# A two-layer decoder trunk on one core: each quarter of the memory tokens is transposed and multiplied at once, and two later steps move by one chunk

## The chip, the core and the metric

The kernel runs on one core of a Trainium2 chip. The time is device microseconds (us) for one execution; the time before is the median of three runs. The trace comes from one profiled execution, and its times count from the start of its span. Engines are named as in the profile: PE (TensorE; its weight loads are PEld), DVE (VectorE), ACT (ScalarE), POOL (GpSimd) and SP (SyncE, which here only issues transfers).

## The reference

`x` and `mem` are 256 tokens of 2048 numbers. Two layers follow one another; each ends in a cross-attention into the memory tokens. The part around the change is the start of layer 0's cross-attention, the keys and values of the normalized memory:

```python
def rms_norm(x, g):
    xf = x.astype(jnp.float32)
    y = xf * lax.rsqrt(jnp.mean(xf * xf, axis=-1, keepdims=True) + EPS)
    return (y * g.astype(jnp.float32)).astype(x.dtype)
...
for l in range(DEPTH):
    h = rms_norm(x, norm_mix_g[l])
    ...
    hx = rms_norm(x, norm_xa_g[l])
    hm = rms_norm(mem, norm_mem_g[l])
    x = x + cross_attention(hx, hm, xa_wq[l], xa_wkv[l], xa_wo[l])
```

where `cross_attention` begins with `k, v = jnp.split(m @ wkv, 2, axis=-1)`. The keys and values of layer 0 depend on the memory alone, so the kernel computes them first, before anything that needs `x`.

## The kernel before

**Chunks and pieces.** All weight matrices are streamed in chunks of 256 columns; there are 136 chunks, numbered in the order of the program (the first 16, from `C_KV0`, are the memory's keys and values of layer 0). A chunk is cut into four pieces (`NP`) of 512 rows each. A piece of weights goes through three stations: SP loads 512 KB into `raw[:, p]`; ACT writes a rounded copy to `wpair` (`split_hi`, line 541); DVE writes the rest, raw minus rounded, beside it (`split_lo`, line 780). PE then multiplies (`piece`, lines 258 and 260): eight pairs of matmuls, one of 512 columns and one of 256, since the other operand (`ypair` or `xpair`) is kept as such a pair too. `raw` and `wpair` have one buffer for each of the four pieces, so a buffer is refilled for the next chunk once the piece of this chunk is done with it.

**The order of the work.** There is no scheduler. Each engine runs a list written out by hand, in its own order, and waits on counting semaphores: PE waits for `lo_ready` (a split piece) and, in chunk 0, for `ypair_ready` (transposed memory); ACT's split waits for the load and for `piece_done`. `slot(c)` on ACT and DVE splits the four pieces of chunk c + 1, with other steps hooked in after a piece or, as `END`, ahead of the last split.

**The memory.** It arrives in four quarters of 512 columns (`load_memory`), interleaved with the four pieces of chunk 0. PE transposes it (`transposes`, line 280) in eight batches of four transposes, two batches to a quarter, into the banks `ps[:, 4 + b % 4]`; ACT scales each batch into the rounded half of `ypair` (`transposed_mem`, line 574, two instructions a batch), DVE writes the other half (`transposed_lo`, line 827). Before the change PE issues the transposes of all quarters first, and then the four pieces of chunk 0; ACT and DVE split piece 0 first, then treat all eight batches, then split pieces 1 to 3.

**The memory sums.** The normalization of the memory is applied after the product. ACT sums the squares (`squares`, line 559), DVE puts the sums on a diagonal (`diagonal`, line 819), PE spreads them with two small matmuls (`spread_sums`, line 289), and then come DVE's `rs_step` (lines 808, 809 and 811) with ACT's root (`rs_root`, line 553) between. Only then can DVE take a chunk's product out of PSUM and scale it (`keys`: `take` at line 799, then line 835). PE's chunk c + 2 uses the same two PSUM banks as chunk c, so its first piece waits for that `take`, by `evac_done`. Before the change the sums are spread after the third piece of chunk 0.

**The x transposes.** `x` is loaded whole after chunk 1's pieces; PE transposes it in two halves, in chunks 1 and 2, and ACT (`transposed_x`) and DVE write `xT` and `xpair`.

Of the kernel before, what the change touches and what calls it, by code (L numbers as in the profile page):

```python
# [33 lines left out]
NP = 4  # L34
# [37 lines left out]
def build(nc, x, mem, params, consts, inv_count, pool_w, w_in_even, w_out_even, w_in_odd, w_out_odd,  # L72
          xa_wq, xa_wkv, xa_wo, out, stop=None):
    with ExitStack() as ctx:
# [9 lines left out]
        xpair = sb("xpair", [P, KT, 2, S], F32R)  # L84
# [3 lines left out]
        xv = sb("xv", [P, 2, D])  # L88
# [155 lines left out]
        def _(pe):  # L244
# [19 lines left out]
            def chunk(c, parity, operand, mode, ready=None, hooks=()):  # L264
                for p in range(NP):
                    piece(c, parity, p, operand, mode, ready)
                    for at, work in hooks:
                        if at == p:
                            work()

            def transposes(src, batches, landed, free):

                for b in batches:
                    landed(b)
                    if b >= 4:
                        pe.wait_ge(free[0], free[1] + b - 3)
                    for kk in range(2):
                        for r in range(2):
                            k = 2 * b + kk
                            last = tr(ps[:, 4 + b % 4, kk * S + r * P:kk * S + (r + 1) * P],  # L280
                                      src[:, r, k * P:(k + 1) * P], ident)
                    last.then_inc(s["tr_done"], 1)
# [75 lines left out]
            def xq_stage(c0, base, x_ready, n_stats):  # L358
# [6 lines left out]
            pe.nop().then_inc(piece_done, 4)  # L365
            pe.wait_ge(ident_in, 32)

            transposes(xv, range(8), lambda b: pe.wait_ge(mem_in[b // 2], 16), (ypair_ready, 0))
            chunk(0, 0, ypair, "T", (ypair_ready, 0), ((2, lambda: (
                pe.wait_ge(const_in, 16),  # L370
                spread_sums(1, (ypair_ready, 8)))),))
            chunk(1, 1, ypair, "T", hooks=((1, lambda: (
                pe.wait_ge(x_in, 16),
                pe.wait_ge(s["rs_raw"], 1),
                transposes(x_nat, range(0, 4), lambda b: None, None))),))
            chunk(2, 0, ypair, "T", hooks=((1, lambda: transposes(x_nat, range(4, 8), lambda b: None, (xpair_ready, 0))),))
            chunk(3, 1, ypair, "T")
            kv(C_KV0, first=2)

            for c in range(C_POOL, C_GATE):  # L380
# [154 lines left out]
        def _(act):  # L535
            fn = nc.scalar.activation

            def split_hi(c, p):
                act.wait_ge(raw_in[p], c * 16 + 16)
                act.wait_ge(piece_done, c * 4 + (p + 1))  # L540
                fn(wpair[:, KP * p:KP * (p + 1), 0, :], raw[:, p], ACT.Copy).then_inc(hi_ready, 1)  # L541

            def slot(c, steps=(), convert=True):
                for p in range(NP):
                    if convert:
                        split_hi(c + 1, p)
                    for at, work in steps:
                        if at == p:
                            work()

            def rs_root(n, dst=rs):
                act.wait_ge(s["rs_raw"], n)
                fn(dst[:, :], dst[:, :], ACT.Sqrt).then_inc(s["rs_root"], 1)

            def squares(n, src, sums):
                for r in range(2):
                    if n + r:
                        act.wait_ge(s["squares_done"], n + r)
                    fn(junk, src[:, r, :], ACT.Square, accum_out=sums[:, r:r + 1]).then_inc(s["squares_done"], 1)

            def transposed_x(batches):
                for b in batches:
                    act.wait_ge(s["tr_done"], 8 + b + 1)
                    fn(xT[:, 2 * b:2 * b + 2, :], ps[:, 4 + b % 4, :].rearrange("p (a b) -> p a b", a=2), ACT.Copy)
                    for kk in range(2):
                        last = fn(xpair[:, 2 * b + kk, 0, :], ps[:, 4 + b % 4, kk * S:(kk + 1) * S], ACT.Copy,
                                  scale=prm("mix0", 2 * b + kk, 1))
                    last.then_inc(s["tr_hi"], 1)

            def transposed_mem(gain, tr0):  # L570
                for b in range(8):
                    act.wait_ge(s["tr_done"], tr0 + b + 1)
                    for kk in range(2):
                        last = fn(ypair[:, 2 * b + kk, 0, :], ps[:, 4 + b % 4, kk * S:(kk + 1) * S], ACT.Copy,
                                  scale=prm(gain, 2 * b + kk, 1))
                    last.then_inc(s["tr_hi"], 1)
# [50 lines left out]

            act.wait_ge(s["eps_ready"], 1)
            act.wait_ge(ident_in, 32)
            split_hi(0, 0)  # L630
            transposed_mem("mem0", 0)
            for p in range(1, NP):
                split_hi(0, p)
            squares(0, xv, mem_ss)
            slot(0, ((3, lambda: rs_root(1, mrs)),))

            def bounds():
                act.wait_ge(s["lb_a"], 2)
                fn(lb_t0, lb_t0, ACT.Exp)
                fn(lb_t1, lb_t1, ACT.Exp).then_inc(s["lb_b"], 1)  # L640

            slot(1, ((2, lambda: transposed_x(range(0, 4))),))
            slot(2, ((2, lambda: transposed_x(range(4, 8))), (3, lambda: squares(2, x_nat, x_ss))))
            slot(3)
            with act.Fori(2, C_POOL // 2, 1) as it:
                for j in range(2):
                    slot(it * 2 + j)
# [125 lines left out]
        def _(dve):  # L773
# [3 lines left out]
            def split_lo(c, p):  # L777
                dve.wait_ge(hi_ready, c * 4 + (p + 1))
                kp = slice(KP * p, KP * (p + 1))
                v.tensor_tensor(wpair[:, kp, 1, :], raw[:, p], wpair[:, kp, 0, :].bitcast(F32),  # L780
                                ALU.subtract).then_inc(lo_ready, 1)

            def slot(c, steps=(), convert=True):


                for p in range(NP):
                    for at, work in steps:
                        if at == END and p == NP - 1:
                            work()
                    if convert:  # L790
                        split_lo(c + 1, p)
                    for at, work in steps:
                        if at == p:
                            work()
# [8 lines left out]
            def rs_step(n, dst=rs, sums=None):  # L803

                dve.wait_ge(s["stats_done"], n)
                width = S if sums is not None else S + 2
                if sums is not None:
                    v.tensor_scalar(dst[:, S:S + 2], sums, 1.0 / D, EPS, ALU.mult, ALU.add)
                v.tensor_scalar(dst[:, 0:width], ps[:, 7, 0:width], 1.0 / D, EPS, ALU.mult, ALU.add).then_inc(s["rs_raw"], 1)
                dve.wait_ge(s["rs_root"], n)  # L810
                v.reciprocal(dst[:, :], dst[:, :]).then_inc(s["rs_ready"], 1)
                dve.wait_ge(s["rs_ready"], n)

            def diagonal(n, sums):
                dve.wait_ge(s["squares_done"], 2 * n)
                if n > 1:
                    dve.wait_ge(s["stats_done"], n - 1)
                for r in range(2):
                    last = v.tensor_scalar(diag[:, r, :], ident, sums[:, r:r + 1], None, ALU.mult)
                last.then_inc(s["diag_ready"], 1)  # L820

            def transposed_lo(dst, gain, hi0, done, batches=range(8)):
                for b in batches:
                    dve.wait_ge(s["tr_hi"], hi0 + b + 1)
                    for kk in range(2):
                        k = 2 * b + kk
                        last = v.scalar_tensor_tensor(dst[:, k, 1, :], ps[:, 4 + b % 4, kk * S:(kk + 1) * S],
                                                      prm(gain, k, 1), dst[:, k, 0, :].bitcast(F32),
                                                      ALU.mult, ALU.subtract)
                    last.then_inc(done, 1)  # L830

            def keys(c0, it, j):
                def work():
                    take(it * 2 + (c0 + j), j, tmp[:, j])
                    v.tensor_tensor(xkT[:, bass.ds(it * 4 + 2 * j, 2), :], tmp[:, j], mrs_row2, ALU.mult).then_inc(s["mem_keys"], 1)
                return work
# [81 lines left out]
            v.nop().then_inc(lo_ready, 4)  # L918
            v.nop().then_inc(evac_done, 2)
            dve.wait_ge(ident_in, 32)  # L920
            split_lo(0, 0)
            transposed_lo(ypair, "mem0", 0, ypair_ready)
            for p in range(1, NP):
                split_lo(0, p)
            diagonal(1, mem_ss)
            slot(0, ((3, lambda: rs_step(1, mrs, mem_ss)), (3, keys(0, 0, 0))))
            slot(1, ((2, lambda: transposed_lo(xpair, "mix0", 8, xpair_ready, range(0, 4))), (END, keys(0, 0, 1))))
            slot(2, ((2, lambda: transposed_lo(xpair, "mix0", 8, xpair_ready, range(4, 8))), (END, keys(0, 1, 0))))
            slot(3, ((END, keys(0, 1, 1)),))

            v.tensor_tensor(lb, prm("bound0"), prm("bound1"), ALU.max).then_inc(s["lb_a"], 1)
            dve.wait_ge(s["lb_a"], 1)
# [363 lines left out]
```

## Time and profile before

| What | Value |
|---|---|
| Median of three runs | 1722.16 us (1721.86 to 1722.63) |
| Span of the profiled execution | 1714.9 us |
| PE busy in the span | 1690.7 us (99%) |
| DVE, ACT, POOL busy | 1111.8, 778.0, 265.3 us |
| Chain that ended last, PE's share | 97% |

The page gives the span from the first to the last instruction and no separate time of the profiled execution; the median of the runs is 7.26 us above that span. A busy PE is not always PE at its full pace: the same instruction can take twice as long at the lower of its two clocks.

### The profile page before, as it was taken

The numbers are of one execution on the slowest core, as the hardware profiler recorded it, in microseconds if no ns is written. First come the engines' busy times: TensorE is split into PE (matmuls) and PEld (weight loads), VectorE is DVE, ScalarE is ACT, GpSimd is POOL, SyncE is SP. The second block draws the span as 40 slices with busy tenths as digits, with TensorE's granted clock in tenths as the row PEclk, the third lists the DMA queues.
The fourth block names the chain that finished last, engine by engine and source line by source line (L and its number), as shares of the span: only waits on it lengthen the run. The fifth ranks groups of instructions, "written<-read, shape, count | busy, mean of one in ns | idle before, by whom it ended". The sixth has DMA issues, their size and how long they took to land.

```text
span 1714.9 us, 26652 instructions
## 1 busy us (share of the span) xinstructions
PE 1690.7 (99%) x9668; PEld 1470.7 (86%) x9668; DVE 1111.8 (65%) x1141; ACT 778.0 (45%) x891; POOL 265.3 (15%) x169
## 2 busy tenths in 40 slices
PE   7999999999999999999999999999999999999998
PEld 6888888888888888888888888888888888888887
DVE  5766697777785665556765666666666666665554
ACT  6633434455454344344533345544554544444332
POOL 0000050110114520045100000000000005600164
PEclk9999999999999999999999999999999999999999
DMA  8566755554554554447566565555555555554353
GB/s 286 184 187 188 229 180 171 164 160 146 158 161 148 188 180 130 152 135 244 161 189 190 185 195 168 155 176 175 171 171 169 169 164 176 181 167 151 119 189 110
DMA packets 291924, 296.65 MB, mean 173 GB/s; under 512 B 8992, under 2 KB 288800, under 8 KB 291616
## 3 DMA queue, kind: packets, MB, share of 16 engines
q1 hardware_dynamic: 291872, 295.94, 55.1%
q8 instruction: 34, 0.56, 0.1%
q14 instruction: 18, 0.15, 0.0%
HBM read 293.81 MB, written 2.10 MB: 173 GB/s over the span
## 4 chain that ended last, share of the span: by engine, by line
PE 97%; DVE 1%; DMA 1%; ACT 0%; SPq 0%; issue 0%; DVEq 0%; ACTq 0%
PE ps L258 59%; PE ps L260 30%; PE ps L350 2%; PE ps L333 2%; PE ps L412 1%; PE ps L440 1%; DMA xv<-mem 1%; DVE wpair L780 0%; PE ps L481 0%; PE ps L472 0%; PE ps L491 0%; PE ps L391 0%; PE ps L280 0%; PE ps L342 0%; PE ps L437 0%; DVE tmp L799 0%
## 5 line engine op out<-in xcount | busy, mean ns | idle before, releaser
L780 DVE TENSOR_TENSOR wpair<-raw,wpair 128x1024 fp32r<-128x1024 f32 x544 | 711.0, 1320 | 380.6 <-ACT wpair L541 372.9
L541 ACT ACTIVATE wpair<-raw 128x1024 fp32r<-128x1024 f32 x544 | 571.6, 1058 | 727.0 <-PE ps L260 718.1
L258 PE MATMUL ps<-xpair,wpair 128*128 128x512 f32 x1920 | 684.7, 400 | 0.0
L258 PE MATMUL ps<-ypair,wpair 128*128 128x512 f32 x1536 | 539.6, 396 | 4.8 <-DVE ypair L867 3.0
L260 PE MATMUL ps<-xpair,wpair 128*128 128x256 f32 x1920 | 536.9, 280 | 0.0
L258 PEld LDWEIGHTS ps<-xpair,wpair 128*128 128x128 f32 x1920 | 360.5, 188 | 85.8 <-issue 1.7
L260 PE MATMUL ps<-ypair,wpair 128*128 128x256 f32 x1536 | 428.6, 279 | 0.0
L260 PEld LDWEIGHTS ps<-xpair,wpair 128*128 128x128 f32 x1920 | 362.2, 189 | 2.1 <-issue 1.7
L258 PEld LDWEIGHTS ps<-ypair,wpair 128*128 128x128 f32 x1536 | 288.4, 188 | 73.8 <-issue 6.0
L260 PEld LDWEIGHTS ps<-ypair,wpair 128*128 128x128 f32 x1536 | 289.7, 189 | 0.3 <-issue 0.2
L799 DVE TENSOR_REDUCE tmp<-ps 128x512 f32<-128x1024 f32 x136 | 166.2, 1222 | 65.9 <-PE ps L260 65.5
L1178 POOL TENSOR_TENSOR xT<-xT,tmp 128x512 f32 (+1 forms) x31 | 71.0, 2290 | 777.9 <-DVEq L898 777.9
L258 PE MATMUL ps<-wpair,ypair 128*128 128x512 f32 x512 | 177.6, 394 | 0.0
L260 PE MATMUL ps<-wpair,ypair 128*128 128x256 f32 x512 | 141.8, 277 | 0.0
L258 PE MATMUL ps<-wpair,xpair 128*128 128x512 f32 x384 | 136.3, 398 | 0.0
L258 PEld LDWEIGHTS ps<-wpair,ypair 128*128 128x128 f32 x512 | 96.0, 188 | 22.3
L260 PE MATMUL ps<-wpair,xpair 128*128 128x256 f32 x384 | 107.4, 280 | 0.0
L260 PEld LDWEIGHTS ps<-wpair,ypair 128*128 128x128 f32 x512 | 96.1, 188 | 0.0
L258 PEld LDWEIGHTS ps<-wpair,xpair 128*128 128x128 f32 x384 | 72.1, 188 | 17.1
L260 PEld LDWEIGHTS ps<-wpair,xpair 128*128 128x128 f32 x384 | 72.5, 189 | 0.0
L902 DVE TENSOR_TENSOR xpair<-scratch,xpair 128x512 f32 (+1 forms) x24 | 17.7, 737 | 75.6 <-ACT xpair L583 75.6
L583 ACT ACTIVATE xpair<-scratch 128x512 f32 (+1 forms) x24 | 15.2, 633 | 93.8 <-POOL scratch L1183 93.8
(179 smaller groups left out, 986.8 us busy)
## 6 DMA issues: line engine op xcount, KB each, us to landing
raw<-xa_wkv SPq DMA_DIRECT2D x128, 512.0 KB, 4.2
raw<-w_in_odd SPq DMA_DIRECT2D x128, 512.0 KB, 3.9
raw<-w_in_even SPq DMA_DIRECT2D x96, 512.0 KB, 3.6
raw<-xa_wq SPq DMA_DIRECT2D x64, 512.0 KB, 3.6
raw<-xa_wo SPq DMA_DIRECT2D x64, 512.0 KB, 3.6
raw<-w_out_even SPq DMA_DIRECT2D x32, 512.0 KB, 4.0
raw<-w_out_odd SPq DMA_DIRECT2D x32, 512.0 KB, 4.5
xv<-mem SPq DMA_DIRECT2D x8, 512.0 KB, 8.1
```

What stands on the lines that cost most here:

```text
L258: mm(bank, still[:, k, 0, tile], move[:, k].rearrange("p h n -> p (h n)"), start=(k == 0), stop=False)
L260: last = mm(bank[:, S:2 * S], still[:, k, 1, tile], move[:, k, 0], start=False, stop=(k == KT - 1))
L333: last = mm(ps[:, 4, r * S:(r + 1) * S], xq_q[:, k, r * P:(r + 1) * P], xkT[:, bass.ds(h * 4 + k, 1), :].rearrange("p a b -> p (a b)"), st ...
L350: last = mm(ps[:, 6 + b // 2, (b % 2) * S:(b % 2 + 1) * S], xq_v[:, m, b * P:(b + 1) * P], xq_pt[:, m, :], start=(m == 0), stop=(m == 1), ...
L412: last = mm(ps[:, 4 + a, :], hg_ken[:, a, :], hg_bd[:, t, :, h * P:(h + 1) * P], start=True, stop=True)
L440: last = mm(ps[:, 5, h * S + n * HC:h * S + (n + 1) * HC], hg_st[:, h, n - 1, :], hg_q[:, h, n * HC:(n + 1) * HC], start=False, stop=(h == ...
L541: fn(wpair[:, KP * p:KP * (p + 1), 0, :], raw[:, p], ACT.Copy).then_inc(hi_ready, 1)
L583: fn(xpair[:, bass.ds(k, 2), 0, :], out_xg, ACT.Copy).then_inc(s["xg_hi"], 1)
L780: v.tensor_tensor(wpair[:, kp, 1, :], raw[:, p], wpair[:, kp, 0, :].bitcast(F32), ALU.subtract).then_inc(lo_ready, 1)
L799: v.tensor_reduce(dst, ps[:, 2 * parity:2 * parity + 2, :].rearrange("p j (h n) -> p j n h", h=2), AX.X, ALU.add).then_inc(evac_done, 1)
L902: v.tensor_tensor(xpair[:, bass.ds(it * 4 + 2 * j, 2), 1, :], out_xg, xpair[:, bass.ds(it * 4 + 2 * j, 2), 0, :].bitcast(F32), ALU.subtrac ...
L1178: g.tensor_tensor(xT[:, blk, :], xT[:, blk, :], tmp[:, j], ALU.add).then_inc(s["x_new"], 1)
```

## The change

Memory and first chunk are interleaved by quarters on PE, ACT and DVE: for each quarter the transposes, then chunk 0's piece for it. The steps for the memory sums move from chunk 0 to chunk 1, and the two halves of the x transposes move from chunks 1 and 2 to chunks 2 and 3. SP's list is unchanged.

```diff
             pe.wait_ge(ident_in, 32)
-            transposes(xv, range(8), lambda b: pe.wait_ge(mem_in[b // 2], 16), (ypair_ready, 0))
-            chunk(0, 0, ypair, "T", (ypair_ready, 0), ((2, lambda: (
+            for p in range(NP):
+                transposes(xv, range(2 * p, 2 * p + 2), lambda b: pe.wait_ge(mem_in[b // 2], 16), (ypair_ready, 0))
+                piece(0, 0, p, ypair, "T", (ypair_ready, 0))
+            chunk(1, 1, ypair, "T", hooks=((2, lambda: (
                 pe.wait_ge(const_in, 16),
                 spread_sums(1, (ypair_ready, 8)))),))
-            chunk(1, 1, ypair, "T", hooks=((1, lambda: (
+            chunk(2, 0, ypair, "T", hooks=((1, lambda: (
                 pe.wait_ge(x_in, 16),
                 pe.wait_ge(s["rs_raw"], 1),
                 transposes(x_nat, range(0, 4), lambda b: None, None))),))
-            chunk(2, 0, ypair, "T", hooks=((1, lambda: transposes(x_nat, range(4, 8), lambda b: None, (xpair_ready, 0))),))
-            chunk(3, 1, ypair, "T")
+            chunk(3, 1, ypair, "T", hooks=((1, lambda: transposes(x_nat, range(4, 8), lambda b: None, (xpair_ready, 0))),))
             kv(C_KV0, first=2)
...
-            split_hi(0, 0)
-            transposed_mem("mem0", 0)
-            for p in range(1, NP):
+            for p in range(NP):
+                transposed_mem("mem0", 0, range(2 * p, 2 * p + 2))
                 split_hi(0, p)
-            squares(0, xv, mem_ss)
-            slot(0, ((3, lambda: rs_root(1, mrs)),))
+            slot(0, ((1, lambda: squares(0, xv, mem_ss)),))
...
-            slot(1, ((2, lambda: transposed_x(range(0, 4))),))
-            slot(2, ((2, lambda: transposed_x(range(4, 8))), (3, lambda: squares(2, x_nat, x_ss))))
-            slot(3)
+            slot(1, ((0, lambda: rs_root(1, mrs)),))
+            slot(2, ((2, lambda: transposed_x(range(0, 4))),))
+            slot(3, ((2, lambda: transposed_x(range(4, 8))), (3, lambda: squares(2, x_nat, x_ss))))
...
-            split_lo(0, 0)
-            transposed_lo(ypair, "mem0", 0, ypair_ready)
-            for p in range(1, NP):
+            for p in range(NP):
+                transposed_lo(ypair, "mem0", 0, ypair_ready, range(2 * p, 2 * p + 2))
                 split_lo(0, p)
-            diagonal(1, mem_ss)
-            slot(0, ((3, lambda: rs_step(1, mrs, mem_ss)), (3, keys(0, 0, 0))))
-            slot(1, ((2, lambda: transposed_lo(xpair, "mix0", 8, xpair_ready, range(0, 4))), (END, keys(0, 0, 1))))
-            slot(2, ((2, lambda: transposed_lo(xpair, "mix0", 8, xpair_ready, range(4, 8))), (END, keys(0, 1, 0))))
-            slot(3, ((END, keys(0, 1, 1)),))
+            slot(0, ((3, lambda: diagonal(1, mem_ss)),))
+            slot(1, ((0, lambda: rs_step(1, mrs, mem_ss)), (0, keys(0, 0, 0)), (END, keys(0, 0, 1))))
+            slot(2, ((2, lambda: transposed_lo(xpair, "mix0", 8, xpair_ready, range(0, 4))), (END, keys(0, 1, 0))))
+            slot(3, ((2, lambda: transposed_lo(xpair, "mix0", 8, xpair_ready, range(4, 8))), (END, keys(0, 1, 1))))
```

At the head of PE's list (- before, + after) stand the transposes of line 280, whose source `xv` holds the memory, and the matmul pairs of lines 258 and 260:

```order
 L243 UNCONDITIONAL_BRANCH
-L280 MATMUL ps<-cst,xv 128x128 x32
+L280 MATMUL ps<-cst,xv 128x128 x8
+L258 MATMUL ps<-ypair,wpair 128x512
+L260 MATMUL ps<-ypair,wpair 128x256
```

The 32 transposes that stood in one run ahead of the first matmul are now four groups of 8, each followed by the eight matmul pairs of one piece.

At the head of ACT's list before the change, from its first instruction to the splits of chunk 1 (541 is `split_hi`, 574 the transposed memory, 559 the squares, 553 the root):

```order
L541 ACT_TABLE_LOAD
L541 ACTIVATE wpair<-raw 128x4x256
L574 ACTIVATE ypair<-ps,par 128x256 x16
L541 ACTIVATE wpair<-raw 128x4x256 x3
L559 ACTIVATE scratch,small<-xv 128x2048 x2
L541 ACTIVATE wpair<-raw 128x4x256 x4
```

The same place after the change (lines are one higher):

```order
L575 ACT_TABLE_LOAD
L575 ACTIVATE ypair<-ps,par 128x256 x4
L542 ACTIVATE wpair<-raw 128x4x256
L575 ACTIVATE ypair<-ps,par 128x256 x4
L542 ACTIVATE wpair<-raw 128x4x256
L575 ACTIVATE ypair<-ps,par 128x256 x4
L542 ACTIVATE wpair<-raw 128x4x256
L575 ACTIVATE ypair<-ps,par 128x256 x4
L542 ACTIVATE wpair<-raw 128x4x256 x3
L560 ACTIVATE scratch,small<-xv 128x2048 x2
```

Each split of chunk 0 now stands behind the four instructions for its own memory quarter; the split of piece 0 stood ahead of all of them.

On DVE after the change, from the last split of chunk 0 on (779 is `split_lo`, 818 the diagonal, 807 to 810 `rs_step`, 798 and 834 the two halves of `keys`):

```order
L779 TENSOR_TENSOR wpair<-raw,wpair 128x4x256 x5
L818 TENSOR_SCALAR sq<-cst,small 128x128 x2
L779 TENSOR_TENSOR wpair<-raw,wpair 128x4x256
L807 TENSOR_SCALAR mrs<-small 128x2
L808 TENSOR_SCALAR mrs<-ps 128x256
L810 RECIPROCAL mrs<-mrs 128x258
L798 TENSOR_REDUCE tmp<-ps 128x512
L834 TENSOR_TENSOR xkT<-tmp,mrs 128x512
L779 TENSOR_TENSOR wpair<-raw,wpair 128x4x256 x2
L798 TENSOR_REDUCE tmp<-ps 128x512
```

The diagonal, which stood ahead of the splits of chunk 1, now follows them, and `rs_step` with the first `take` now follows the first split of chunk 2.

## Rows read from the trace of the kernel before

**Rows 1.** The page: span, engines' busy time, chain that ended last.

```profile
span 1714.9 us, 26652 instructions
...
PE 1690.7 (99%) x9668; PEld 1470.7 (86%) x9668; DVE 1111.8 (65%) x1141; ACT 778.0 (45%) x891; POOL 265.3 (15%) x169
...
PE 97%; DVE 1%; DMA 1%; ACT 0%; SPq 0%; issue 0%; DVEq 0%; ACTq 0%
```

**Rows 2.** PE's waits in the whole span: total us, times, longest us.

```profile
PE ps L280 <- DMA xv<-mem: 7.6, 3, 6.5
PE ps L280 <- DVE ypair L827: 3.9, 5, 2.0
```

**Rows 3.** Timeline, opening: start us, us, engine, line, operation, [idle before and releaser].

```profile
6.55 1.94 PE L280 MATMUL ps<-cst,xv 128*128 128x128 f32 x8 [6.55 <-DMA xv<-mem]
...
8.01 1.28 ACT L541 ACT_TABLE_LOAD   x1 [8.01 <-DMA raw<-xa_wkv]
...
9.22 1.97 PE L280 MATMUL ps<-cst,xv 128*128 128x128 f32 x8 [0.73 <-DMA xv<-mem]
9.31 1.06 ACT L541 ACTIVATE wpair<-raw 128x1024 fp32r<-128x1024 f32 x1
...
12.63 1.94 PE L280 MATMUL ps<-cst,xv 128*128 128x128 f32 x8 [1.44 <-DVE ypair L827]
...
14.93 1.97 PE L280 MATMUL ps<-cst,xv 128*128 128x128 f32 x8 [0.36 <-DMA xv<-mem]
16.09 1.69 ACT L574 ACTIVATE ypair<-ps,par 128x256 fp32r<-128x256 f32 x4 [0.64 <-PE ps L280]
...
17.67 2.95 ACT L541 ACTIVATE wpair<-raw 128x1024 fp32r<-128x1024 f32 x3
...
18.76 3.50 DVE L780 TENSOR_TENSOR wpair<-raw,wpair 128x1024 fp32r<-128x1024 f32 x3
...
20.04 0.19 PEld L258 LDWEIGHTS ps<-ypair,wpair 128*128 128x128 f32 x1 [0.28 <-DVE wpair L780]
```

**Rows 4.** Timeline of PE, chunk 0: first matmuls of pieces, sums, start of chunk 1.

```profile
16.55 0.78 PE L258 MATMUL ps<-ypair,wpair 128*128 128x512 f32 x1
...
17.34 0.53 PE L258 MATMUL ps<-ypair,wpair 128*128 128x512 f32 x1
...
20.04 0.50 PE L258 MATMUL ps<-ypair,wpair 128*128 128x512 f32 x1
...
22.95 0.40 PE L258 MATMUL ps<-ypair,wpair 128*128 128x512 f32 x1
...
25.44 0.40 PE L258 MATMUL ps<-ypair,wpair 128*128 128x512 f32 x1
...
26.15 0.48 PE L258 MATMUL ps<-ypair,wpair 128*128 128x512 f32 x1
...
29.01 0.39 PE L258 MATMUL ps<-ypair,wpair 128*128 128x512 f32 x1
```

**Rows 5.** The chain, in order of time: the first half of the x transposes.

```profile
34.72 1.75 PE ps L280 x16
```

**Rows 6.** Timeline of DVE after the sums of layer 1's query stage.

```profile
1503.69 0.42 DVE L809 TENSOR_SCALAR rs<-ps 128x258 f32<-128x258 f32 x1
...
1504.60 1.77 DVE L811 RECIPROCAL rs<-rs 128x258 f32<-128x258 f32 x1 [0.48 <-ACT rs L553]
1506.40 1.22 DVE L799 TENSOR_REDUCE tmp<-ps 128x512 f32<-128x1024 f32 x1
```

**Rows 7.** Timeline of PE: memory transposes of layer 1; last transposes of the output.

```profile
821.01 0.63 PE L280 MATMUL ps<-cst,xv 128*128 128x128 f32 x4 [2.02 <-DVE ypair L827]
...
1701.42 2.79 PE L509 MATMUL ps<-cst,xkT 128*128 128x128 f32 x24
```

**Rows 8.** Windows: PE, PEld, DVE, ACT, POOL busy, PEclk, DMA share, GB/s.

```profile
7.00:8.00 1.00, 1.00 (x6) 1.00 (x6) 0.00 (x0) 0.00 (x0) 0.00 (x0) 1.00 1.04 356
...
1707.00:1707.50 0.50, 0.50 (x5) 0.25 (x3) 0.45 (x2) 0.28 (x1) 0.00 (x0) 0.73 0.00 0
```

More of the change, by code:

```diff
@@ L568, in transposed_x, with transposed_mem @@
                     last.then_inc(s["tr_hi"], 1)
-            def transposed_mem(gain, tr0):
-                for b in range(8):
+            def transposed_mem(gain, tr0, batches=range(8)):
+                for b in batches:
                     act.wait_ge(s["tr_done"], tr0 + b + 1)
```

## The prediction

> **What bounds the kernel now.** I read the page first. PE is busy for 99% of the span and carries 97% of the chain that ended last [rows 1]: from the moment its dense work starts, the end is that start plus PE's own work plus whatever makes PE wait. A change at the opening can only move that start or add waits; nothing later has idle time to give it back. The list of waits says how much there is to win. PE waits 7.6 us for the memory transfers, 6.5 of it before its first instruction, and in the whole span 3.9 us ahead of transposes for DVE [rows 2].
>
> Then I read the opening as a timeline [rows 3]. PE's four groups of eight transposes start at 6.55, 9.22, 12.63 and 14.93 us, as the quarters land. All of chunk 0's first conversions happen meanwhile on ACT and DVE, so PE goes from the last group straight into the first piece: the groups last 1.97 us from 14.93, the first matmul starts at 16.55 [rows 4]. It waits once more, 0.28 us, for the split of piece 1 at 20.04. Chunk 1 starts at 29.01. Within chunk 0 the sums cost what the step from 25.44 to 26.15 has over a usual pair of matmuls: a piece of eight pairs takes 2.91 us, from 20.04 to 22.95, so a pair 0.36 and the sums 0.71 - 0.36 = 0.35. Without them chunk 0 would end at 28.66 us. That is the number to compare with.
>
> **The pace of PE.** At the opening a group of eight transposes takes 1.94 us, 0.243 each [rows 3]; sixteen of the same shape later take 1.75 us, 0.109 each [rows 5]. The granted clock is written as 1.00 in both places, also at 7 us [rows 8], so here the pace tells the level better than the column does: 0.243 fits the lower level, 1.2 GHz, and 0.109 the upper, 2.4 GHz. The first pair of matmuls also takes long, 0.79 us from 16.55 to 17.34; the other seven of the piece take 20.04 - 0.28 - 17.34 = 2.42 us, 0.35 each [rows 3, 4], so the pace doubled about there. For a piece at the lower level I take 2 x 2.91 = 5.8 us; the upper bound is 8 x 0.79 = 6.3.
>
> **The change, part by part.**
>
> *First part: transposes, then their piece, quarter by quarter.* PE works its list in order. So the transposes of quarter 1 now stand behind the matmuls of piece 0, and these wait for ACT and DVE: for four instructions that scale quarter 0, then (the order shows the split behind them) for ACT's split, then for DVE's. PE has nothing else in its list for that time. The cost of this hand-over stands in the trace before as one chain, because there the last quarter and the next split happen to follow one another [rows 3]: transposes start at 14.93, ACT scales from 16.09, splits from 17.67, DVE subtracts from 18.76, PE's weights load at 20.04. That is 5.11 us from the first transpose to the first matmul, of which PE works 1.97 and idles 3.1. With transposes at the upper level the first batch of four is ready 4 x (0.243 - 0.109) = 0.54 us sooner: 4.57 us, of which PE works 0.87 and idles 3.7.
>
> Quarter 0 has an extra: ACT's first instruction loads a table, 8.01 to 9.31 us, until now while it waited for nothing but the first weights [rows 3]. Now the first instruction is the scaling, and the load falls between the first transposes and it. I add 1.30: the first matmul comes at 6.55 + 5.11 + 1.30 = 12.96 us, 3.6 us earlier than now. The lower bound, if the load is done ahead of the wait, is 11.66.
>
> From there each quarter is a serial unit: piece, hand-over, piece. Weights and memory are no limit any more; the last quarter's transposes start at 14.93 already now, and the new schedule reaches them far later. The first piece starts at the lower level, as 10 us of transposes have not raised the pace before: 12.96 + 5.8 = 18.8 us. Then there are two ends.
>
> - Upper level from there on: three times 4.57 + 2.91 = 7.48, so chunk 0 ends at 18.8 + 22.4 = 41.2 us, 12.5 us after 28.66.
> - Lower level in every piece and group: three times 5.11 + 5.8 = 10.9, so it ends at 51.5 us, 22.8 us after.
>
> What the rows say between these ends: PE sat idle for 2.02 us at 821 us, and the four transposes right behind took 0.63 us to the end of the last, the quick pace [rows 7]. At the end of the kernel, with the last matmuls of 512 columns over by 1701.42 and transposes and one-column products behind them [rows 7], the granted clock falls from 1.00 to 0.5 in the half microsecond after 1707.0 (its mean there is 0.73) [rows 8], though PE was busy nearly all along. The new gap, 3.7 us idle and 4.6 between matmuls, is longer than the one that did nothing and shorter than the stretch that ended in a fall. I take the middle, a fall in some of the three gaps: (12.5 + 22.8) / 2 = 17.7 us, less 1 us because the first piece may find the quick pace before its end (before the change it did right after the first pair). That makes 16.7 us.
>
> The Trainium skill, in "TensorE: Matmul & The Clock Gate", section "HAM oscillation — how this bites in real kernels", describes a kernel whose matmul groups wait for the next data and start at 1.2 GHz after the wait, "Every single K-tile." By that page the sum would be the second end, 22.8 us; the 2.02 us gap of this trace, which changed nothing, neither confirms nor denies it for a longer one.
>
> *Second part: the sums one chunk later.* They are spread behind piece 2 of chunk 1; PE then has one piece, 2.91 us, and next chunk 2, whose first piece needs chunk 0's banks. These come free by `take`, and `take` is now queued on DVE behind `rs_step`. The same four steps in layer 1's query stage run from 1503.69 to 1506.40 + 1.22 = 1507.62 us, 3.9 us [rows 6], plus 0.2 for the first small instruction and the signals. So PE waits 4.1 - 2.9 = 1.2 us ahead of chunk 2; before, it had a whole chunk of cover. The `rs_step` also stands behind the first split of chunk 2, whose weights are loaded behind all of `x`; if these land late, the wait grows to some 2.5. I take 1.5. The diagonal, squares and root themselves are hidden behind chunk 1's matmuls on engines with 35% and more of their time free [rows 1]; behind the waiting `take` the splits of chunk 2's later pieces queue, and PE needs them only a piece later.
>
> *Third part: the x transposes one chunk later.* Same instructions, same places in the chunk, with the loads earlier relative to them: nothing. If this cover were missing, PE would wait for the 1.75 us [rows 5] at most once per half.
>
> **Sum.** 16.7 + 1.5 = 18.2 us on the span of 1714.9, so 1733.1; with the 7.26 us that the median of the runs lies above the span, 1740.4. I say 1740.
>
> **The rivals.**
>
> *The upper level holds once reached.* 12.5 + 1.5 = 14.0 us, 1736; with the table load hidden, no stall at chunk 2 and a first piece that speeds up early it is 12.5 - 1.3 - 1.5 + 1.5 = 11.2 at least, less another half: 1732. For it: the idle of 2.02 us. Against: the new idle is nearly twice that.
>
> *The lower level returns in every gap.* 22.8 + 1.5 = 24.3 us, 1746; with slow pieces of 6.3 us, 2 us more, 1748. For it: the fall at the end came with PE busy. This is where the page named above would put it. Against: between a piece and the next transposes PE has no gap, so it works densely for 7 us and more, and before the change the pace rose in less.
>
> *The overlap pays.* If the hand-over cost PE nothing, the end of chunk 0 would hang on the last quarter alone: 14.93 + 5.11 + 2.91 = 22.95, 5.7 us earlier, and with the stall 4.2 us won: 1718. The point that decides: from 6.55 to 14.93 three quarters would have to pass, 2.8 us each, and a piece alone takes 2.91; to break even after the stall, the four quarters must fit into 28.66 - 1.5 - 6.55 = 20.6 us, 5.15 each, which after 2.91 of matmuls and 0.87 of transposes leaves 1.4 us for steps that take 3.7.
>
> *No measurable change.* It would need the idle time to be given back later, and PE has none [rows 1, 2].
>
> **How the numbers follow.** The clock falls in some gaps: 0.52, 1740 (1737 to 1744). It holds: 0.25, 1732 to 1737. It falls in all: 0.18, 1744 to 1748. The overlap pays: 0.02. No measurable change: 0.03. A range of 1732 to 1748 leaves out little more than the last two. About 0.2% (3.4 us) is what a measurement of this kernel can tell from no change: slower 0.95, within 0.03, faster 0.02.
>
> **What the new profile would show.** Right: four groups of eight transposes some 7 to 11 us apart, not 2 to 3; ahead of each piece of chunk 0 a wait of PE of 3 to 4 us, ended by DVE's split; chunk 0 over between 40 and 52 us; one wait of 1 to 2.5 us at the head of chunk 2, ended by `take`; from chunk 3 on the same pace as before. Durations of matmuls in the pieces tell the level. Wrong: if PE's first matmul of a piece comes within 2 us of the end of its transposes, the hand-over is mis-sized; if PE waits again at chunk 3 or 4, the moved steps cost more than I say.

## The result and the profile after

The changed kernel takes 1741.09 us (median; 1738.73 to 1744.61) beside 1722.01 us for the kernel before (four runs each): a ratio of 1.0114, 95% interval 1.0091 to 1.0136, so it is slower by 1.1%. Medians and ratios in this document leave out two of the twelve runs of one later kernel, which at 1856.13 and 5983.1 us ran in a slow state. The profiled execution spans 1737.0 us; its time is 1738.73, 1.73 us above its span.

The page of the changed kernel, against [rows 1]:

```profile
span 1737.0 us, 26652 instructions
...
PE 1699.1 (98%) x9668; PEld 1478.8 (85%) x9668; DVE 1111.0 (64%) x1141; ACT 777.8 (45%) x891; POOL 265.4 (15%) x169
...
PE 97%; DVE 2%; ACT 1%; DMA 0%; issue 0%; DVEq 0%; SPq 0%; ACTq 0%
```

The instructions are the same in number, but PE is busy for 8.4 us more. Of these, 6.1 us lie ahead of the end of chunk 5's `take`, where some matmuls ran at the lower clock; the other 2.3 come later (last section). The list of PE's waits, against [rows 2] (total us, times, longest):

```profile
PE ps L258 <- DVE wpair L779: 14.7, 4, 4.4
PE ps L280 <- DMA xv<-mem: 6.9, 1, 6.9
...
PE ps L258 <- DVE tmp L798: 1.3, 1, 1.3
```

Four waits for a split, of 3.4 us and more each, and one for the first `take` are new. Only the first transpose now waits for a memory transfer. The timeline of the opening (PE's transposes of line 280 and first matmuls of pieces; for quarters 0 and 1 also ACT, lines 575 and 542, and DVE, lines 826 and 779) shows where they lie, against [rows 3, 4]:

```profile
6.85 1.94 PE L280 MATMUL ps<-cst,xv 128*128 128x128 f32 x8 [6.85 <-DMA xv<-mem]
...
8.05 1.28 ACT L575 ACT_TABLE_LOAD   x1 [8.05 <-PE ps L280]
9.34 1.57 ACT L575 ACTIVATE ypair<-ps,par 128x256 fp32r<-128x256 f32 x4
10.78 1.07 ACT L542 ACTIVATE wpair<-raw 128x1024 fp32r<-128x1024 f32 x1
...
11.89 1.23 DVE L779 TENSOR_TENSOR wpair<-raw,wpair 128x1024 fp32r<-128x1024 f32 x1
...
13.21 0.77 PE L258 MATMUL ps<-ypair,wpair 128*128 128x512 f32 x1 [4.42 <-DVE wpair L779]
...
17.73 1.03 PE L280 MATMUL ps<-cst,xv 128*128 128x128 f32 x8
18.37 1.57 ACT L575 ACTIVATE ypair<-ps,par 128x256 fp32r<-128x256 f32 x4 [6.51 <-PE ps L280]
19.81 1.07 ACT L542 ACTIVATE wpair<-raw 128x1024 fp32r<-128x1024 f32 x1
20.91 1.22 DVE L779 TENSOR_TENSOR wpair<-raw,wpair 128x1024 fp32r<-128x1024 f32 x1
22.19 0.50 PE L258 MATMUL ps<-ypair,wpair 128*128 128x512 f32 x1 [3.42 <-DVE wpair L779]
...
26.30 1.42 PE L280 MATMUL ps<-cst,xv 128*128 128x128 f32 x8
31.14 0.80 PE L258 MATMUL ps<-ypair,wpair 128*128 128x512 f32 x1 [3.42 <-DVE wpair L779]
31.95 0.63 PE L258 MATMUL ps<-ypair,wpair 128*128 128x512 f32 x1
...
32.59 0.63 PE L258 MATMUL ps<-ypair,wpair 128*128 128x512 f32 x1
...
36.43 1.47 PE L280 MATMUL ps<-cst,xv 128*128 128x128 f32 x8
41.32 0.79 PE L258 MATMUL ps<-ypair,wpair 128*128 128x512 f32 x1 [3.43 <-DVE wpair L779]
...
46.61 0.63 PE L258 MATMUL ps<-ypair,wpair 128*128 128x512 f32 x1
```

The reader is to see the staircase: transposes, ACT's scaling, ACT's split, DVE's split, and only then the piece, four times over. Before the change the groups of transposes were 2.3 to 3.4 us apart; now they are 8.6 to 10.9 apart. Chunk 1 starts at 46.61 us.

The granted clock in windows of 1 us of the changed kernel (columns as in [rows 8]):

```profile
23.00:24.00 1.00, 1.00 (x7) 0.91 (x6) 0.00 (x0) 0.00 (x0) 0.00 (x0) 0.83 0.59 138
24.00:25.00 1.00, 1.00 (x4) 0.81 (x4) 0.00 (x0) 0.00 (x0) 0.00 (x0) 0.50 1.02 358
...
27.00:28.00 1.00, 0.72 (x6) 0.47 (x4) 0.00 (x0) 0.68 (x2) 0.00 (x0) 0.96 0.00 0
28.00:29.00 1.00, 0.00 (x0) 0.00 (x0) 0.81 (x3) 1.00 (x4) 0.00 (x0) 1.00 0.00 0
...
30.00:31.00 1.00, 0.00 (x0) 0.00 (x0) 1.00 (x1) 0.00 (x0) 0.00 (x0) 0.74 0.00 0
31.00:32.00 1.00, 0.86 (x3) 0.77 (x4) 0.08 (x1) 0.00 (x0) 0.00 (x0) 0.50 0.00 0
...
38.00:39.00 1.00, 0.00 (x0) 0.00 (x0) 0.63 (x2) 1.00 (x4) 0.00 (x0) 1.00 0.00 0
...
41.00:42.00 1.00, 0.68 (x2) 0.59 (x3) 1.00 (x2) 1.00 (x2) 0.00 (x0) 0.50 0.00 0
```

The last number but two in a row is the granted clock. After the first wait of 3.42 us it falls in the middle of piece 1, whose first four pairs are quick; after the other two it is at 0.50 (1.2 GHz) for the whole of pieces 2 and 3. It is back at 1.00 when PE idles again. A pair of matmuls at 0.50 takes 0.64 us (31.95 to 32.59) where the quick pace is 0.35.

Last, the head of chunk 2 (PE, then DVE's take):

```profile
58.24 0.40 PE L258 MATMUL ps<-ypair,wpair 128*128 128x512 f32 x1
58.79 1.23 DVE L798 TENSOR_REDUCE tmp<-ps 128x512 f32<-128x1024 f32 x1
...
60.07 0.50 PE L258 MATMUL ps<-ypair,wpair 128*128 128x512 f32 x1 [1.32 <-DVE tmp L798]
...
108.26 1.23 DVE L798 TENSOR_REDUCE tmp<-ps 128x512 f32<-128x1024 f32 x1 [0.46 <-PE ps L260]
```

The last row is the `take` of chunk 5. Before, it stood at 88.39 us:

```profile
88.39 1.22 DVE L799 TENSOR_REDUCE tmp<-ps 128x512 f32<-128x1024 f32 x1 [0.46 <-PE ps L260]
```

From there to chunk 20 the distance to the kernel before stays at 19.9 us, so that is what the opening cost. The spans differ by 22.1 us. The other 2.2 us arise later, and other kernels of this document gain or lose as much there (last section), so they are not put down to the change.

### The profile page after: what moved, and what is told of

Read it like the earlier page. It is cut to its first block, busy times and chain, and to the rows that moved or that the text cites. A ratio compares the mean times of both kernels' runs of the same rounds, so it can differ in the third digit from the quotient of the medians.

```text
span 1737.0 us, 26652 instructions
## 1 busy us (share of the span) xinstructions
PE 1699.1 (98%) x9668; PEld 1478.8 (85%) x9668; DVE 1111.0 (64%) x1141; ACT 777.8 (45%) x891; POOL 265.4 (15%) x169
## 4 chain that ended last, share of the span: by engine, by line
PE 97%; DVE 2%; ACT 1%; DMA 0%; issue 0%; DVEq 0%; SPq 0%; ACTq 0%
PE ps L258 58%; PE ps L260 29%; PE ps L350 2%; PE ps L333 2%; PE ps L413 1%; DVE wpair L779 1%; PE ps L441 1%; PE ps L280 1%; DVE ypair L826 0%; PE ps L482 0%; PE ps L473 0%; PE ps L492 0%; PE ps L392 0%; DMA xv<-mem 0%; DVE tmp L798 0%; PE ps L342 0%
## 5 line engine op out<-in xcount | busy, mean ns | idle before, releaser
L258 PE MATMUL ps<-ypair,wpair 128*128 128x512 f32 x1536 | 547.4, 401 | 20.8 <-DVE wpair L779 14.7
L258 PEld LDWEIGHTS ps<-ypair,wpair 128*128 128x128 f32 x1536 | 292.2, 190 | 91.5 <-DVE wpair L779 11.0
L260 PEld LDWEIGHTS ps<-ypair,wpair 128*128 128x128 f32 x1536 | 293.8, 191 | 0.3 <-issue 0.2
```

What stands on the lines that cost most here:

```text
L258: mm(bank, still[:, k, 0, tile], move[:, k].rearrange("p h n -> p (h n)"), start=(k == 0), stop=False)
L260: last = mm(bank[:, S:2 * S], still[:, k, 1, tile], move[:, k, 0], start=False, stop=(k == KT - 1))
```

## The experiments

Times of the kernel before on the chip of these runs: median 1718.09 us for the first four, 1717.92 for the last three. Each ratio is to the runs behind that median; it weighs all of them, and so lies up to 0.001 from the quotient of the two medians. The expectations start from the 1722 and 1741 us above; in these runs the kernel before takes some 4 us less, and the changed kernel was not run again beside them. So the trace, above all the `take` of chunk 5, says more about a difference of a few us than the absolute times do. Line numbers shift by a few from kernel to kernel.

**Only the moved steps.** Sums and x transposes one chunk later, opening as before the change. The diff is against the changed kernel; ACT and DVE get their old opening back in the same way.

```diff
-            for p in range(NP):
-                transposes(xv, range(2 * p, 2 * p + 2), lambda b: pe.wait_ge(mem_in[b // 2], 16), (ypair_ready, 0))
-                piece(0, 0, p, ypair, "T", (ypair_ready, 0))
+            transposes(xv, range(8), lambda b: pe.wait_ge(mem_in[b // 2], 16), (ypair_ready, 0))
+            chunk(0, 0, ypair, "T", (ypair_ready, 0))
```

> The memory sums and the x transposes one chunk later, but the opening of the kernel before (all transposes, then all pieces). My theory, that the loss comes from the hand-over inside chunk 0 and that the moved steps cost only the wait for the first take: PE waits once at the head of chunk 2, 1.2 to 1.5 us, ended by DVE's take; chunk 5 ends 1.2 to 1.6 us later than in the kernel before, and the time is 1723 to 1724 us. Rival, that the moved steps carry the loss (x transposes or splits queued behind the take): waits of PE in chunks 2 to 5 of 5 us and more, a time of 1730 us or above.

Measured: 1720.95 us, ratio 1.0013 (1.0004 to 1.0023). Its list of PE's waits has one new entry:

```profile
PE ps L258 <- DVE tmp L798: 1.3, 1, 1.3
```

The take of chunk 5 is 1.87 us later, of which 0.29 is a later first memory quarter (6.84 us). The time is below the 1723 to 1724 us expected, which started from 1722. The rival falls: the moved steps cost the one wait, and the x transposes nothing that shows.

**Sums behind the first piece of chunk 1.**

```diff
-            chunk(1, 1, ypair, "T", hooks=((2, lambda: (
+            chunk(1, 1, ypair, "T", hooks=((0, lambda: (
...
-            slot(0, ((3, lambda: diagonal(1, mem_ss)),))
-            slot(1, ((0, lambda: rs_step(1, mrs, mem_ss)), (0, keys(0, 0, 0)), (END, keys(0, 0, 1))))
+            slot(0, ((1, lambda: diagonal(1, mem_ss)), (3, lambda: rs_step(1, mrs, mem_ss)), (3, keys(0, 0, 0))))
+            slot(1, ((END, keys(0, 0, 1)),))
```

ACT's root moves in the same way.

> The changed kernel, with the sums spread after the first piece of chunk 1 instead of the third, and with the scale step and the first take behind the last split of chunk 1 instead of the first split of chunk 2. My theory, that the wait at the head of chunk 2 is the take that has only one piece of cover: the wait of 1.32 us is gone, nothing else changes in chunk 0, and the time falls by 1.3 to 1.5 us, to about 1739.6 us. Rival, that the wait comes from something else at that place (the load of chunk 2's weights behind x): a wait of at least 1 us stays there, ended by a split.

Measured: 1735.32 us, ratio 1.0107 (1.0079 to 1.0135), not to be told from the change by the runs. In the list of waits those of the opening are as before, and no entry for a take is left:

```profile
PE ps L258 <- DVE wpair L779: 14.7, 4, 4.4
```

Chunk 1 starts later here, which I had not expected (47.53 us; the clock fell before piece 1 as well), yet the take of chunk 5 comes 0.7 us earlier than in the change. The wait at chunk 2 was the take's.

**Extra matmuls in the waits.** They write a PSUM bank that chunk 1 overwrites, so nothing of them reaches the output.

```diff
                 transposes(xv, range(2 * p, 2 * p + 2), lambda b: pe.wait_ge(mem_in[b // 2], 16), (ypair_ready, 0))
+                for _ in range(3 if p else 2):
+                    mm(ps[:, 2, :], ident, xv[:, 0, 0:512], start=True, stop=True, skip_group_check=True)
                 piece(0, 0, p, ypair, "T", (ypair_ready, 0))
```

> The changed kernel, with extra matmuls of 512 columns whose result nobody reads (two behind the first group of transposes, three behind each other group), which PE does where it now waits; the waits themselves stay. My theory, that part of the loss is the lower clock after each wait: from piece 1 on every pair of matmuls takes 0.35 us instead of 0.64, the granted clock stays at 1.00, chunk 1 starts at 39 to 41 us instead of 46.6, and the time falls by 6 to 8 us, to 1733 to 1735 us. Rival, that the waits alone are the cost and the pace of the pieces is the same for another reason: the pieces keep 0.64 us a pair, and the time stays at 1739 to 1745 us, or grows by the extra work.

Measured: 1733.62 us, ratio 1.0088 (1.0065 to 1.0110). A window inside the third piece, and the group of 512-column matmuls from 20 to 38 us, pieces 1 to 3 (busy us, mean ns; idle and its releaser):

```profile
29.00:30.00 1.00, 1.00 (x7) 0.88 (x6) 0.00 (x0) 0.00 (x0) 0.00 (x0) 1.00 0.77 196
```

```profile
L258 PE MATMUL ps<-ypair,wpair 128*128 128x512 f32 x24 | 8.9, 411 | 2.5 <-DVE wpair L781 2.5
```

and the same group of the changed kernel from 31 to 46.6 us, its two slow pieces 2 and 3:

```profile
L258 PE MATMUL ps<-ypair,wpair 128*128 128x512 f32 x16 | 10.4, 649 | 6.8 <-DVE wpair L779 6.8
```

With PE kept at work the clock stays at 1.00 and the matmuls take 411 ns instead of 649. Chunk 1 starts at 38.23 us, 8.4 us earlier than in the change, though the hand-overs are as long to 0.4 us (4.46 to 4.47 us for quarters 1 to 3). So of the 17.95 us by which chunk 0 ends later (46.61 - 28.66, the sums left out) the lower clock holds some 8; the other 9.6 (38.23 - 28.66) stay with the hand-overs. The take of chunk 5 comes 8.0 us earlier than in the change; the ratios, 1.0088 and 1.0114, agree in direction, but their intervals overlap. My figure for chunk 1's start was 0.8 us too late, because piece 0 was quick too.

**Transposes one quarter ahead on PE.**

```diff
+            quarter(0)
             for p in range(NP):
-                transposes(xv, range(2 * p, 2 * p + 2), lambda b: pe.wait_ge(mem_in[b // 2], 16), (ypair_ready, 0))
+                if p + 1 < NP:
+                    quarter(p + 1)
                 piece(0, 0, p, ypair, "T", (ypair_ready, 0))
```

`quarter(p)` is the line with `transposes` that is taken out of the loop.

> The changed kernel, with PE's list alone altered: the transposes of quarter p + 1 stand ahead of piece p, so each group is issued one piece earlier; ACT's and DVE's lists are as in the change. My theory, that the cost is each group standing behind the piece before it while its hand-over of 4.6 to 5.1 us has no cover: the hand-overs of quarters 1 to 3 run beside the pieces, PE's waits inside chunk 0 shrink from 14.7 us to 4 to 7 (the first stays), chunk 1 starts at 29 to 31 us instead of 46.6, and the time is 1722 to 1726 us. Rival, that ACT and DVE themselves have too much work in chunk 0 with the scaling ahead of each split: the waits ahead of pieces 1 to 3 stay above 2 us each, and the time stays above 1732 us.

Measured: 1723.42 us, ratio 1.0030 (1.0016 to 1.0044). PE's waits for splits and takes:

```profile
PE ps L258 <- DVE tmp L803: 3.0, 1, 3.0
...
PE ps L258 <- DVE wpair L784: 2.4, 2, 1.8
```

The waits inside chunk 0 fell from 14.7 to 2.4 us, more than I had expected, and chunk 1 starts at 28.46 us: nearly the whole loss is gone by PE's order alone. What is left is at the head of chunk 2, where the wait has grown to 3.0 us. ACT's and DVE's timeline shows why:

```profile
37.07 1.06 ACT L547 ACTIVATE wpair<-raw 128x1024 fp32r<-128x1024 f32 x1 [5.12 <-DMA raw<-xa_wkv]
...
38.16 1.23 DVE L784 TENSOR_TENSOR wpair<-raw,wpair 128x1024 fp32r<-128x1024 f32 x1 [4.37 <-ACT wpair L547]
39.31 0.16 DVE L812 TENSOR_SCALAR mrs<-small 128x2 f32<-128x2 f32 x1
```

PE behind that wait:

```profile
43.36 0.76 PE L258 MATMUL ps<-ypair,wpair 128*128 128x512 f32 x1 [3.03 <-DVE tmp L803]
44.13 0.63 PE L258 MATMUL ps<-ypair,wpair 128*128 128x512 f32 x1
```

The scale step stands behind the first split of chunk 2, whose weights come behind all of `x` in SP's list; the sums were spread at 36.94, but the step starts at 39.31. And PE pays twice: the first pair behind the wait takes 0.77 us (43.36 to 44.13), at the lower clock, and four more take 0.64.

**Splits ahead of the quarters.** ACT's part; DVE's `split_lo` and `transposed_lo` change places in the same way.

```diff
             for p in range(NP):
-                transposed_mem("mem0", 0, range(2 * p, 2 * p + 2))
                 split_hi(0, p)
+                transposed_mem("mem0", 0, range(2 * p, 2 * p + 2))
```

> The changed kernel, with the split of each piece of chunk 0 ahead of its memory quarter on ACT and DVE, instead of behind it; PE's list as in the change. My theory, that the hand-over is one serial chain on ACT and DVE and the split lies on it: at the quick pace the first matmul of pieces 1 to 3 comes 3.3 us after the first transpose instead of 4.46, PE's waits there are 2.1 to 2.4 us instead of 3.42, and the time falls by 3 to 4 us against the change; by up to 10 us if the clock no longer falls in the shorter waits. Rival, that the order of the two on ACT and DVE does not matter, since the sum of their work is the same: waits of 3.4 us as before, and no difference in time.

Measured: 1731.31 us, ratio 1.0079 (1.0062 to 1.0095). The waits now end with the scaled memory instead of a split:

```profile
PE ps L258 <- DVE ypair L826: 11.9, 4, 5.1
```

The three later ones take (11.9 - 5.1) / 3 = 2.27 us, as expected. Chunk 1 starts at 37.87 us, 8.7 earlier than in the change, and the take of chunk 5 comes 9.0 earlier, near the upper end of what I allowed: in pieces 1 and 2 the clock did not fall at all, in piece 3 it did for five pairs.

**Transposes ahead, and the sums behind the first piece** (both edits from above).

> Transposes one quarter ahead of the pieces on PE, and the memory sums behind the first piece of chunk 1. With the transposes ahead alone, chunk 1 started at 28.46 us, but PE waited 3.0 us at the head of chunk 2 for the first take, and the pace was low behind that wait. My theory, that this wait is what is left of the loss and comes from the sums' late place: no wait at the head of chunk 2, all pairs behind it at 0.35 us, chunk 5 ends within 1 us of the kernel before, and the time is the same as before within 0.15%. Rival, that the x load ahead of chunk 2's weights is what is late there: PE waits there for a split of chunk 2 by 1 us or more, and the time stays 0.2% or more above the kernel before.

Measured: 1717.76 us, ratio 0.9996 (0.9983 to 1.0009). No wait for a take or for a split of chunk 2 is left; the take of chunk 5 comes 1.02 us after that of the kernel before, just above the 1 us expected, and the first piece ran slow for all of its eight pairs. So by the runs the loss is gone, and in the trace the two causes are all of it but some 1 us.

**A version meant to beat both.**

```diff
-            for p in range(NP):
-                transposes(xv, range(2 * p, 2 * p + 2), lambda b: pe.wait_ge(mem_in[b // 2], 16), (ypair_ready, 0))
+            for q, p in (((0, 1), 0), ((2, 3), 1), ((), 2), ((), 3)):
+                for b in q:
+                    quarter(b)
                 piece(0, 0, p, ypair, "T", (ypair_ready, 0))
...
+            fn(lb_t0[:, 0:1], eps, ACT.Copy)
...
+                if p:
+                    split_hi(0, p)
                 transposed_mem("mem0", 0, range(2 * p, 2 * p + 2))
-                split_hi(0, p)
+                if not p:
+                    split_hi(0, p)
```

DVE's two steps are ordered like ACT's, and the sums move as above.

> The transposes of quarters 0 and 1 ahead of piece 0 and those of quarters 2 and 3 ahead of piece 1, the splits of pieces 1 to 3 ahead of their quarters, the sums behind the first piece of chunk 1, and ACT's table loaded ahead of its first wait by one instruction on a single column. My theory, that the first piece can use the time in which the memory still lands, provided no hand-over is left uncovered: piece 0 starts at 11.6 to 12.2 us, no wait of PE inside chunk 0 after it above 0.5 us, chunk 1 starts at 26.8 to 27.8 us instead of 29.01, chunk 5 ends 1 to 2 us sooner than in the kernel before, and the time is 0.05 to 0.12% below it, too little to be told from no change by the runs alone. Rival, that piece 0 at the low pace only moves the same work to a slower clock: chunk 1 starts no sooner than 28.5 us.

Measured: 1714.46 us, ratio 0.9989 (0.9977 to 1.0000). Its timeline (PE: the pieces and the second half of the transposes; then the start of chunk 1):

```profile
11.67 0.77 PE L258 MATMUL ps<-ypair,wpair 128*128 128x512 f32 x1 [0.30 <-issue]
...
15.59 1.91 PE L280 MATMUL ps<-cst,xv 128*128 128x128 f32 x16
...
17.25 0.47 PE L258 MATMUL ps<-ypair,wpair 128*128 128x512 f32 x1
...
25.66 0.39 PE L258 MATMUL ps<-ypair,wpair 128*128 128x512 f32 x1
```

PE never waits in chunk 0 after 11.67 us, and the take of chunk 5 comes 2.84 us sooner than before, 0.17% of the time. The runs agree in size, but their interval reaches up to 1.0000; the trace shows the gain, in one execution of each kernel. It was more than I had forecast (chunk 1 starts 1.1 us ahead of the range, chunk 5 ends 0.8 ahead of it): piece 0 found the quick pace after four pairs. Since all the edits of this version were made at once, their shares were not measured.

| Kernel | Chunk 1 starts, us | PE's waits for chunk 0's pieces, us | Wait at chunk 2, us | Take of chunk 5, us |
|---|---|---|---|---|
| before | 29.01 (with the sums) | 0.28 | none | 88.39 |
| changed | 46.61 | 14.7 | 1.3 | 108.26 |
| only the moved steps | 28.88 | none | 1.3 | 90.26 |
| sums behind the first piece | 47.53 | 14.7 | none | 107.52 |
| extra matmuls | 38.23 | 3.5 | 1.8 | 100.24 |
| splits ahead | 37.87 | 11.9 | 1.3 | 99.25 |
| transposes ahead | 28.46 | 2.4 | 3.0 | 93.12 |
| transposes ahead, sums early | 29.52 | 2.1 | none | 89.41 |
| the last version | 25.66 | 0.3 | none | 85.55 |

## Why the prediction was right

**Where the cost lies.** It forecast 1740 us and measured were 1741.09, for the stated reason: each quarter became a serial unit on PE. The signs it named came too: four groups of transposes 8.6 to 10.9 us apart, waits of 3.42 us ahead of pieces 1 to 3 (4.42 ahead of piece 0, above its 3 to 4), chunk 0 over at 46.61, one wait at chunk 2. That PE's own order was the cause is shown by moving the transposes ahead, which took the loss inside chunk 0 away with everything else left alone. One reading was off without weight: not all groups of the old trace started as the quarters landed; the third, at 12.63, waited for DVE [rows 3].

**The hand-over.** Forecast from one chain that happened to lie in the old trace: 5.11 us at the low pace, 4.57 at the quick one. Measured from the first transpose to the first matmul: 22.19 - 17.73 = 4.46, 31.14 - 26.30 = 4.84 and 41.32 - 36.43 = 4.89. The first, with the table load that now follows the first transposes (8.05 us, released by PE), took 13.21 - 6.85 = 6.36 against 6.41.

**The pieces.** A slow piece was taken as 5.8 us and took 5.29 (31.14 to 36.43): the low pace is 0.64 us a pair, not 0.73. The error was the doubling: 0.64 is 1.8 times the quick 0.35, not twice, and the 2.91 that was doubled holds a start of its own (the first pair of its piece took 0.44). Piece 0 took 4.52 (forecast 4.8), piece 1 4.11.

**The clock.** Here the number was better than its reason. The middle between the two ends was the choice, for a fall in some of the three gaps. The clock fell around all three: during piece 1, which began at the quick pace, and ahead of pieces 2 and 3, which were slow throughout. By its condition that is nearer to the rival in which the lower level returns in every gap. By the sizes that the runs give, both ends are lower than forecast (12.5 and 22.8 us): quick throughout behind piece 0, 17.73 + 3 x (4.46 + 2.92) = 39.87, or 11.2 us (2.92 is a piece with the extra matmuls, 20.54 to 23.46); slow throughout, 13.21 + 5.29 + 3 x (4.89 + 5.29) = 49.04, or 20.4 us. Measured were 46.61 - 28.66 = 17.95 us, nearer to the slow end, where the forecast of 16.7 was just under the middle of its own two. More of chunk 0 was slow than forecast, and being slow cost less than forecast; that the two nearly cancel was luck.

The extra matmuls show that the clock is a cause of its own, worth some 8 us of the 17.95. The page "TensorE: Matmul & The Clock Gate" of the Trainium skill, section "HAM oscillation — how this bites in real kernels", has a kernel whose matmul groups start at 1.2 GHz after each wait, "Every single K-tile." The trace agrees with that for pieces 2 and 3, which began at 0.50, and not for piece 1, which began at 1.00.

**The wait at chunk 2.** Forecast 1.5 us, measured 1.32, and 1.3 with the moved steps alone. The mechanism named for a longer one, weights of chunk 2 behind `x`, did not act in the change, where the scale step waited for the sums, but did in the kernel with the transposes ahead, 3.0 us.

**The x transposes.** Forecast at nothing; beside the one for the take, no wait appears in chunks 2 to 5 of the kernel with the moved steps alone.

**The step from the span to the median.** The prediction took 7.26 us for what lies around the span. In the changed kernel that is 1.73 us, and in every run whose span is on record 1.7 to 1.9, so the profiled execution of the kernel before was some 5.5 us quicker than the median of its runs. This misreading did no harm to the time, since the sum is the same as 18.2 us on that median. The span that it gives, 1733.1, was 3.9 us short of 1737.0: 1.7 us in the opening (19.9 and not 18.2) and 2.2 in the later stages. So the agreement of the medians within 1.1 us is closer than the terms deserve.

**The rivals.** The overlap did not pay: the hand-over kept its length and had no cover. The lower bound of 1732 is some 1 us lower than its own terms: 11.2 us on 1722.16 are 1733.4, and half a microsecond less is 1732.9.

## What to carry to other kernels

Putting a consumer directly behind its producer's group on an engine that works its list in order exposes the whole chain between them on other engines, once for each group; issue the producer one group ahead, and the chain has a group of work as cover. Such a chain can often be measured in the old trace where two of its steps happen to follow one another. On TensorE a new wait can cost twice, as idle time and as the lower clock around it: those of 3.42 us did in this kernel, the one of 1.32 us at chunk 2 did not. And when a wait at the end of a chain is moved, look for what frees the buffers that are needed next.

## What was not expected of the hardware

The clock's steps came late for PE's work. In the changed kernel it rose within 27 to 28 us, as piece 1 and the transposes behind it ended, stood at 1.00 while PE idled, fell within the last microsecond of the wait (0.74 from 30 to 31 us) and was at 0.50 when piece 2 came; PE's fastest clock was given to its waits. The same wait can end either way: with the sums early, where chunk 0's lists are the change's, the clock was at 0.50 in the last microsecond of the wait ahead of piece 1 (21 to 22 us) and all of that piece was slow, while in the change it fell only after four quick pairs. Waits of 2.28 us still had mixed outcomes: with the splits ahead, two left the pace alone and the third was followed by five slow pairs.

Dense stretches of the same matmuls have two paces although the granted clock reads 1.00 in both. The matmuls of layer 1's value chunks in a window of 140 us, from 860 us in the kernel before and from 878 us in the changed one:

```profile
L258 PE MATMUL ps<-wpair,ypair 128*128 128x512 f32 x247 | 85.7, 393 | 0.0
```

```profile
L258 PE MATMUL ps<-wpair,ypair 128*128 128x512 f32 x237 | 83.8, 399 | 0.0
```

A chunk takes 11.09 us at the one pace and 11.31 at the other, in that same stage: 11.09 in the profiles of the kernel before, the last version and those with the sums early, the transposes ahead and the splits ahead; 11.31 in the change and in those with only the moved steps, the extra matmuls, and the transposes ahead with the sums early. Two kernels with the same opening, the change and the sums early, are on different sides. A pace lasts for tens of chunks and is worth several us: behind the take of chunk 5 the profiled executions gain up to 1.5 us on the kernel before or lose up to 5.3. That is of the size of the 0.3% by which runs scatter, though it is not shown that it is all of it, and it is why the take of chunk 5 judges an opening better than the end of the span does. What sets the pace stays open.
